# Plain fp32 second-block projections, read straight from 20 landing places

### Which function is being tuned?

```python
def second_block(x, ...):
    xn = rms_norm_2(x, norm1_g)
    proj = xn @ w_in + b_in
    ...
    conv_out = conv_group(conv_in, conv_dw_w, conv_dw_b, conv_ln_g, conv_ln_b)
    attn_out = swa_group(q, k, v, positions, q_norm_g, k_norm_g, attn_sinks)
    mixed = jnp.concatenate([conv_out, attn_out], axis=-1)
    x = x + mixed @ w_out
    x = x + peer(rms_norm_2(x, norm2_g), peer_w_q, peer_sub_keys, peer_u, peer_v)

def peer(xn, peer_w_q, peer_sub_keys, peer_u, peer_v):
    qh = (xt @ peer_w_q).reshape(T, PEER_HEADS, 2, PEER_HALF)
    sub = jnp.einsum("thpc,hpnc->thpn", qh, peer_sub_keys).astype(jnp.float32)
    v1, i1 = lax.top_k(sub[:, :, 0], PEER_TOPK)
    v2, i2 = lax.top_k(sub[:, :, 1], PEER_TOPK)
    ...
    u_sel = jnp.take(peer_u, ec, axis=0)
    ...
    v_sel = jnp.take(peer_v, ec, axis=0)
```

### Which lines change?

The second block's 116 units are no longer split. TensorE waits for a unit's arrival and multiplies it as plain fp32. Activations keep one fp32 copy; a matmul uses 64 or 32 columns of the array, and consecutive matmuls go to consecutive column groups (two groups of 64, or four of 32) and to the matching partitions of one bank; `turn_rows` adds the groups. The memory of the split parts becomes 12 more landing places, filled two by one transfer, so there are 20. The keys' and values' units are multiplied in plain fp32 into one half of a bank, and `add_halves` goes. All conversions and splits placed among the second block's other work are gone.

```diff
+LAST_RING = 20
+def last_pos(g):
...
+def in_pairs(g):
+    return g >= B2 and last_pos(g) >= RAW2
+def arrival(g):
+    if in_pairs(g):
+        return RAW2 + (last_pos(g) - RAW2) // 2
+    return raw_slot(B2 + last_pos(g) if g >= B2 else g)
 FILL = []
 for _g in range(UNITS):
-    FILL.append(1 + sum(raw_slot(_k) == raw_slot(_g) for _k in range(_g)))
+    FILL.append(1 + sum(arrival(_k) == arrival(_g) for _k in range(_g)) // (2 if in_pairs(_g) else 1))
...
+        spare_w, spare_more = view(under_w_, 0, 2, RING, SLOT), view(arena, MORE_W, 2, W2 - RING, SLOT)
         more_w = view(more_w_, 0, 2, W2 - RING, SLOT)
 
+        def pair_of(g):
+            s = slot_of(B2 - W2 + (last_pos(g) - RAW2) // 2, W2)
+            return spare_w[:, :, s, :] if s < RING else spare_more[:, :, s - RING, :]
         def raw_of(g):
-            s = raw_slot(g)
+            if in_pairs(g):
+                return pair_of(g)[:, last_pos(g) % 2, :]
+            s = raw_slot(B2 + last_pos(g) if g >= B2 else g)
             return raw[:, s, :] if s < RING else more_raw[:, s - RING, :]
...
+        spare_in, landed = s_x + [s_lr, s_par], [32] * 4 + [64, 16]
+        assert len(spare_in) == (LAST_RING - RAW2) // 2
+        def arrival_sem(g):
+            n = arrival(g)
+            return w_in[n] if n < RAW2 else spare_in[n - RAW2]
+        def arrived_at(g):
+            n = arrival(g)
+            return 16 * FILL[g] + (landed[n - RAW2] if n >= RAW2 else 0)
...
-                if before is not None:
+                if in_pairs(g):
+                    if last_pos(g) % 2 == 0:
+                        sp.wait_ge(w_used, g + 2 - LAST_RING if g >= B2 + LAST_RING
+                                   else B2 - W2 + (g - B2 - RAW2) // 2 + 1)
+                        sp.dma_start(pair_of(g), A[name][j:j + 2].rearrange("j p n -> p j n"))\
+                            .then_inc(arrival_sem(g), 16)
+                    return
+                if g >= B2 + LAST_RING:
+                    sp.wait_ge(w_used, g + 1 - LAST_RING)
+                elif before is not None:
                     if before == G0 - 1 and g >= G0 + RING:
                         sp.wait_ge(w_used, before + 1)
                     else:
                         wait_split(sp, before)
-                sp.dma_start(raw_of(g)[:, 0:width], A[name][j, :, 0:width]).then_inc(w_in[raw_slot(g)], 16)
+                sp.dma_start(raw_of(g)[:, 0:width], A[name][j, :, 0:width]).then_inc(arrival_sem(g), 16)
...
-            def rows_unit(b, g, pair, k0, cols, first, last):
-                wait_split(pe, g)
-                out = bank(b)[0:2 * (cols.stop - cols.start), :]
+            def arrived(g):
+                pe.wait_ge(arrival_sem(g), arrived_at(g))
+            def rows_unit(b, g, x, k0, cols, at, steps=DT):
+                arrived(g)
+                n = cols.stop - cols.start
+                groups = P // n
                 for k in range(SLOT // ROW):
-                    still = pair[:, :, k0 + k, cols].rearrange("p n t -> p (t n)")
-                    for part, w in enumerate((w_hi(g), w_lo(g))):
-                        ins = pe.matmul(out, still, w[:, k * ROW:(k + 1) * ROW],
-                                        start=first and k == part == 0, stop=last and k == part == 1)
+                    rows = slice((at + k) % groups * n, (at + k) % groups * n + n)
+                    ins = pe.matmul(bank(b)[rows, :], x[:, k0 + k, cols], raw_of(g)[:, k * ROW:(k + 1) * ROW],
+                                    start=at + k < groups, stop=at + k >= steps - groups)
                 ins.then_inc(w_used, 1)
+            def full_tile(b, g, x):
+                for n in range(2):
+                    arrived(g + n)
+                    for c in range(UKT):
+                        ins = pe.matmul(bank(b)[:, 0:N1], raw_of(g + n)[:, c * P:(c + 1) * P], x[:, UKT * n + c, :],
+                                        start=n == c == 0, stop=n == 1 and c == UKT - 1)
+                    ins.then_inc(w_used, 1)
...
-                                    ROWS[0:2 * width, n % 2, c * P:(c + 1) * P], JOIN[width][0:2 * width, :],
+                                    ROWS[:, n % 2, c * P:(c + 1) * P], JOIN[width],
...
-                    pair_unit(2 + n, B2 + 6 * WT + 2 * n + k, U2HL, UKT * k, first=k == 0, last=k == 1,
-                              cols=slice(0, N1)).then_inc(w_used, 1)
-                    if n == k == 0:
-                        turn_rows(5, 4, OWN, P)
+                full_tile(2 + n, B2 + 6 * WT + 2 * n, U2)
...
-            pe.wait_ge(ml_ready, 2 + WT + 1)
+            pe.wait_ge(ln_out, WT)
             for j in range(DT):
-                rows_unit(j // 4, O2 + j, MIX2, WT + 2 * (j % 4), own, j % 4 == 0, False)
+                rows_unit(j // 4, O2 + j, MIX2, WT + 2 * (j % 4), own, 2 * (j % 4))
...
-            converted = [B2 + W2]
-            def convert_to(n):
-                for g in range(converted[0], min(B2 + n, UNITS)):
...
-            def keep_rows(n, b, rows):
+            def keep_rows(n, b, done, scale=1.0):
 
 
                 if n >= 2:
                     act.wait_ge(rows_turned, n - 1)
-                if n == 0:
-                    act.wait_ge(row_rstd, 1)
-                rstd_of = {2 * NCV: ROW_RSTD[:, 0:1], 2 * OWN: ROW_RSTD[0:2 * OWN, 1:2]}[rows] if n < 6 else 1.0
-                act.activation(ROWS[0:rows, n % 2, :], bank(b)[0:rows, :], ACT.Identity if n < 6 else ACT.Copy,
-                               scale=rstd_of).then_inc(rows_kept, 1)
-            convert_to(SQUARES_AFTER + W2)
+                act.wait_ge(w_used, done)
+                act.activation(ROWS[:, n % 2, :], bank(b), ACT.Identity if n < 6 else ACT.Copy, scale=scale)\
+                    .then_inc(rows_kept, 1)
...
-            split_up_to = [B2 + W2 - 1]
-            def split_to(n):
-                for g in range(split_up_to[0], min(B2 + n, UNITS)):
-                    if low_maker(g) == "dve":
-                        split(g)
-                split_up_to[0] = B2 + n
-            split_to(SQUARES_AFTER + W2)
...
-                pairs = ident[0:2 * n, 0:2 * n].rearrange("p (t n) -> p n t", n=2)
-                dve.tensor_tensor(JOIN[n][0:2 * n], pairs[:, 0], pairs[:, 1], ALU.add)
+                dve.tensor_reduce(JOIN[n], ident.rearrange("p (n t) -> p t n", t=n), AX, ALU.add)
...
-            add_halves(VT2, 3, N1)
-            link(add_halves(QKB[:, NQ:NQK], 2, N1))
-            dve.tensor_tensor(VT2, VT2, rstdN, ALU.mult)
-            link(dve.tensor_tensor(QKB[:, NQ:NQK], QKB[:, NQ:NQK], rstdN, ALU.mult))
+            dve.tensor_tensor(VT2, bank(3)[:, 0:N1], rstdN, ALU.mult)
+            link(dve.tensor_tensor(QKB[:, NQ:NQK], bank(2)[:, 0:N1], rstdN, ALU.mult))
```

More of the change, by code:

```diff
@@ L111, in raw_slot @@
     return slot_of(g, RAW2)
+LAST_RING = 20
+def last_pos(g):
+    return (g - B2) % LAST_RING
 def last_in_slot(g, late):
@@ L322, in build @@
         raw_ = ctx.enter_context(sb("raw", RING * SLOT))
+        with sb("under_w", 2 * RING * SLOT) as under_w_:
+            pass
         wh_ = ctx.enter_context(sb("wh", RING * SLOT, F32R))
@@ L480, in place @@
             return view(arena, at, *shape)
-        U2HL = view(uhl_, 0, DT, N1, 2).rearrange("p c t n -> p n c t")
-        MIX2, XNHL = (view(uhl_, D + OWN * P + n * 2 * DT * OWN, DT, OWN, 2).rearrange("p c t n -> p n c t")
-                      for n in range(2))
+        U2 = view(under_, 0, DT, N1)
+        MIX2 = view(under_, D + OWN * P, DT, OWN)
         PROD = view(xT_, 0, WT // 2, OWN, CONV_K)
@@ L496, in build @@
         CV, SG, HP = place(2 * WT, NCV), place(WT, NCV), place(WT, NCV)
-        CONV, CMID, CSQ, CACT = (place(WT, OWN) for _ in range(4))
+        CONV, CMID, CSQ = (place(WT, OWN) for _ in range(3))
         VT2, VB = place(N1), place(2 * P)
@@ L707, in _ @@
             splits(G0, B2 - G0)
-            splits(B2, W2)
             pool.wait_ge(w_used, B2)
             pool.dma_start(CONS2[:, :], A["con2"]).then_inc(s_con2, 16)
-            splits(B2 + W2, 2 * UKT)
             pool.wait_ge(x_own, 1)
             pool.dma_start(KEYS, A["keys"]).then_inc(s_con, 16)
-            splits(B2 + W2 + 2 * UKT, UNITS - B2 - W2 - 2 * UKT)
             pool.wait_ge(conv_done, 1)
-            wait_split(pool, UNITS - 2)
+            pool.wait_ge(w_used, BASE["out2"])
             pool.memset(XN_T[2 * OWN:P, :].bitcast(F32), 0.0).then_inc(zeroed, 1)
@@ L1131, in _ @@
                     if b == 0:
-                        pe.wait_ge(u_ready, 2 * DT + 2 * k + 2)
+                        pe.wait_ge(uh_ready, 4 + 2 * k + 2)
                     if b == 2 and k == 0:
                         pe.wait_ge(rstd_ready, 5)
-                    rows_unit(b, B2 + UKT * b + k, U2HL, 2 * k, late_conv, k == 0, k == UKT - 1)
+                    rows_unit(b, B2 + UKT * b + k, U2, 2 * k, late_conv, 2 * k)
                     if b == 0 and k == SQUARES_AFTER:
@@ L1145, in _ @@
                 for k in range(UKT):
```

(124 more changed lines are left out.)

### What did one profiled run look like?

How to read it: one execution, slowest core, us unless ns; L and a number is a source line. 1 busy time by engine, 2 the same in 40 slices (tenths; PEclk the granted TensorE clock), 3 DMA queues, 4 the chain that set the end, 5 groups by cost and what they waited for, 6 DMA issues and landing times.

```text
span 1645.4 us, 26313 instructions; the slowest of 8 cores (1626.7 to 1645.4 us)
## 1 busy us (share of the span) xinstructions
PE 1431.6 (87%) x10712; PEld 1184.6 (72%) x10712; DVE 1053.0 (64%) x1448; ACT 798.1 (49%) x1218; POOL 885.0 (54%) x455
## 2 busy tenths in 40 slices
PE   5999999998888899999999999999866867477777
PEld 4887878787776889999999999999643534222222
DVE  5442667766464886666666658777898787733334
ACT  5435565545443456555555555555654656310000
POOL 2457644323446556555555555777766487533230
PEclk9999999989999999999999999999877898789999
DMA  7766534331001678777777776888876696299997
GB/s 230 206 198 197 181 117 128 124 111 45 28 16 47 205 225 284 252 252 255 255 258 253 252 243 205 261 271 248 273 250 216 195 299 208 84 329 344 333 340 252
DMA packets 92136, 348.40 MB, mean 212 GB/s; under 512 B 10816, under 2 KB 15056, under 8 KB 83696
## 3 DMA queue, kind: packets, MB, share of 16 engines
q1 hardware_dynamic: 76912, 272.25, 51.0%
q0 software_dynamic: 11936, 72.11, 13.5%
q10 hardware_dynamic: 3168, 2.36, 0.6%
HBM read 345.62 MB, written 1.05 MB: 211 GB/s over the span
## 4 chain that ended last, share of the span: by engine, by line
PE 57%; DVE 22%; DMA 12%; ACT 3%; issue 3%; POOL 3%; SPq 0%; ACTq 0%; DVEq 0%; POOLq 0%
PE ps L761 28%; PE ps L763 12%; DMA arena<-v,raw 10%; DVE wl L1710 6%; PE ps L748 4%; PE ps L1012 3%; DVE more_w L1710 2%; PE ps L816 2%; POOL wl L633 2%; PE ps L1277 1%; ACT wh L1307 1%; DMA xT<-x 1%; DVE arena L2304 1%; DVE xT L2131 1%; PE ps L1111 1%
## 5 line engine op out<-in xcount | busy, mean ns | idle before, releaser
L633 POOL TENSOR_TENSOR wl<-raw,wh 128x1024 fp32r<-128x1024 f32 x143 | 363.4, 2546 | 332.5 <-ACT wh L1307 331.6
L761 PE MATMUL ps<-uhl,wh 128*128 128x320 f32 (+2 forms) x1504 | 423.2, 362 | 28.9 <-DVE uhl L1691 20.4
L1307 ACT ACTIVATE wh<-raw 128x1024 fp32r<-128x1024 f32 (+1 forms) x266 | 271.7, 1042 | 204.8 <-PE ps L763 91.2
L763 PE MATMUL ps<-uhl,wl 128*128 128x160 f32 (+2 forms) x1504 | 368.8, 245 | 0.0
L761 PEld LDWEIGHTS ps<-uhl,wh 128*128 128x128 f32 x1504 | 290.4, 193 | 38.7 <-issue 21.4
L763 PEld LDWEIGHTS ps<-uhl,wl 128*128 128x128 f32 x1504 | 295.1, 196 | 0.4 <-issue 0.2
L1710 DVE TENSOR_TENSOR wl<-raw,wh 128x1024 fp32r<-128x1024 f32 (+1 forms) x123 | 235.5, 1920 | 34.9 <-ACT wh L1307 34.8
L633 POOL TENSOR_TENSOR wl<-arena,wh 128x1024 fp32r<-128x1024 f32 x64 | 169.8, 2656 | 100.3 <-ACT wh L1307 100.2
L1307 ACT ACTIVATE wh<-arena 128x1024 fp32r<-128x1024 f32 (+1 forms) x128 | 128.6, 1026 | 85.0 <-PE ps L763 57.8
L2304 DVE SCALAR_TENSOR_TENSOR arena<-arena,ps 128x2048 f32<-128x2048 f32 x32 | 73.2, 2287 | 132.2 <-DMA arena<-v,raw 132.2
L1710 DVE TENSOR_TENSOR wl<-arena,wh 128x1024 fp32r<-128x1024 f32 (+1 forms) x64 | 139.8, 2190 | 9.7 <-ACT wh L1307 9.7
(11 more groups left out here) (395 smaller groups left out, 2835.1 us busy)
## 6 DMA issues: line engine op xcount, KB each, us to landing
raw<-w_gu SPq DMA_DIRECT2D x88, 512.0 KB, 5.0
arena<-w_gu SPq DMA_DIRECT2D x88, 512.0 KB, 4.9
raw<-w_z SPq DMA_DIRECT2D x54, 512.0 KB, 4.2
raw<-w_qkv SPq DMA_DIRECT2D x48, 512.0 KB, 5.0
raw<-w_out SPq DMA_DIRECT2D x48, 512.0 KB, 4.6
raw<-w_down SPq DMA_DIRECT2D x40, 512.0 KB, 5.1
arena<-w_down SPq DMA_DIRECT2D x40, 512.0 KB, 5.1
raw<-w_in SPq DMA_DIRECT2D x28, 512.0 KB, 5.5
```

The lines of the kernel that those rows point to most:

```text
L633: pool.tensor_tensor(w_lo(g)[:, 0:width], raw_of(g)[:, 0:width], w_hi(g)[:, 0:width].bitcast(F32), ALU.subtract).then_inc(lo_by["pool"], 1)
L761: pe.matmul(bank(b)[:, at:at + 2 * n].rearrange("p (n t) -> p n t", n=2), w_hi(g)[:, tile_c], pair[:, :, k0 + c, cols], start=first and c ...
L763: ins = pe.matmul(bank(b)[:, at:at + n], w_lo(g)[:, tile_c], pair[:, 0, k0 + c, cols], start=False, stop=last and c == kt - 1, skip_group_ ...
L1307: act.activation(w_hi(g)[:, 0:width], raw_of(g)[:, 0:width], ACT.Copy).then_inc(hi_ready, 1)
```

### What were the times without the change?

| | |
|---|---|
| median of 3 runs | 1643.39 us (1637.89 to 1747.28) |
| profiled execution, span | 1645.4 us |
| spans of the 8 cores in it | 1626.7 to 1645.4 us |
| TensorE, VectorE, ScalarE, GpSimd busy | 87%, 64%, 49%, 54% |
| mean granted TensorE clock of that core | 0.943 |
| `rows_unit` matmuls (L1111) of that core | first at 1163.6 us, last at 1415.6 us |
| bytes moved over the span | 348.40 MB, mean 212 GB/s |

### What happened to the run time?

New time over old: 0.9545, so faster.

The changed kernel takes 1566.61 us (median of 4 runs, 1563.62 to 1570.93) against 1643.18 us (median of 4): a ratio of 0.9545, 95% interval 0.9518 to 0.9571. It is 4.6% faster, some 75 us. Some executions of each kernel run in a slower state, with a lower granted clock on one die; the ratios compare the fast runs alone, so they differ a little from the quotients of the medians. The profiled execution's slowest core has a span of 1561.7 us.

What follows compares the result with a forecast made beforehand. Transfers were to bound the second block's stage: 190 us for 58 MB plus 5 us of stops, about 195 us, 57 less. 1643 - 57 is 1586; a few us at the start make 1584 us, range 1562 to 1610.

Steps and rivals of the forecast that it cites:

- VectorE's splits set the pace before: Second block's 116 units: VectorE's back-to-back splits, 3.3 us per second unit, set 2.17 us a unit; TensorE needs only 1.07.
- Column groups overlap: Second block's fp32 matmuls: groups overlap, so a unit takes about 0.9 us on two groups, 0.5 to 0.8 on four.
- The strongest way to the other side: Second block: groups don't overlap or the clock falls to half; stage 247 us, kernel 1638 us, no faster.
- Transfers set the pace after: Second block's stage after the change: transfers, at 1.72 us a unit of 0.524 MB, set the pace, not TensorE.
- The rate of the transfers: Second block's weight loads: 305 GB/s, from readings of 313 and 296 GB/s.
- The sum: Second block's stage: 58 MB or 190 us of transfers plus 5 us for stops, about 195 us, 57 us less.
- Five us for TensorE's stops: Second block: 5 us added for TensorE's stops that some 34 us of lead from twenty places doesn't cover.
- A few us at the start: Second block's start no longer waits for splits: a few us gained, taking the forecast from 1586 to 1584 us.
- Selection and gathers unchanged: After the second block's stage: selection and gathers stay as they were, with no gain or loss.

### Why was the prediction right, and where it missed?

**The cause of the gain.** The kernel is 4.6% faster (0.9545, interval 0.9518 to 0.9571) because the second block's stage of 116 weight units no longer waits for VectorE and GpSimd to make low parts of the weights, and goes at the pace of the transfers instead: 174 us on the slowest core, with the transfer engines 98% busy, in place of 252 us at 71%. In the kernel before, low parts for only 64 of a unit's 1024 columns brought 45 of the 75 us; so the splitting time is the main cause. The changed kernel with 8 landing places instead of 20 is 64 us faster than before. So plain fp32 straight from the landed weights, with no conversion, brings some 19 us on top of cheap splits, and the 12 further places some 11 us. From the intervals I estimate these two at 12 and 8 us either way. The stage itself, by the median of the eight cores, says the same: 250 us before, 206 with cheap splits, 189 with plain fp32 and 8 places, 177 with 20.

**VectorE's splits set the pace before: right in the main.** The prediction read this off a chain of back-to-back splits of 3.3 us by VectorE. Cheap splits by VectorE and GpSimd together bear it out for the greater part; VectorE's alone were not tried. The 3.3 us were the long ones: the 46 splits that VectorE made from 1210 us on took 2.6 us on average. Part of the rest lay in the order of the work: with splits of 0.22 us a load still waited up to 11.6 us for one, as the splits stood behind conversions, and these behind the attention's small steps.

**Column groups overlap: right, with one size missed.** The prediction took 0.9 us a unit on two groups and 0.5 to 0.8 us on four from eight small matmuls on four groups. Measured were 0.91, and 0.53 where two units had landed; a unit that came alone took 1.05, more than forecast, which cost nothing seen here as TensorE was then waiting for transfers anyway. The strongest way to the other side was that the groups don't overlap or that the clock falls to half, at 1638 us. With the groups used one after another the same matmuls took 0.90 us each within a group, TensorE was busy for 188 of the stage's 200 us, and the kernel took 1593.39 us, still faster than before (0.9671), because the groups overlap where they change; no run had them fully serial. The clock did not fall to half either: it was 0.87 over the changed kernel's stage, and 0.76 or more in every 20 us of it.

**Transfers set the pace after: right.** With half the bytes and the same matmuls the stage took 135 us and the kernel 1525.12 us in the one run made, and TensorE waited for no transfer.

**The rate of the transfers: the term that was mis-sized.** The sum was 58 MB at 305 GB/s, 190 us. The bytes were right (57.8 MB), the rate was 332 GB/s, so 174 us. 305 was a mean of 313 and 296 GB/s from stretches in which the transfer engines were busy for 94% and 87%; divided by these shares, the same two readings give 333 and 340 GB/s. A rate at partial load was taken for the rate at full load. This is 16 us, by far the largest part of the miss of 17 (1584 forecast, 1566.61 measured). The five us below make the stage's error 21 us on the slowest core, whose stage was the shortest of the eight; against their median of 177 us it is 18. The two us that the sum took off for the start go the other way.

**Five us for TensorE's stops: not needed.** The loads never stopped for them: transfers were at 98% over the whole stage. With 8 places TensorE's stop in the norm of queries and keys did leave a gap of 9.6 us in which no load was issued; 20 places, some 32 us of lead at 1.6 us a unit, bridged it.

**A few us at the start: not shown.** On the slowest cores the stage's first matmul came at 1163.6 us before and at 1162.9 us after. But the cores of one execution differ by 15 to 19 us in this, and their medians are 1154 and 1149 us, so a gain of a few us can be neither shown nor ruled out.

**Selection and gathers unchanged: right.** From the start of the last projection matmul to the first gather of the chain it took some 17.4 us before and after. From there to the end the slowest cores took 212.5 and 207.6 us, but these are different cores. From the last projection matmul's start to the end the eight cores took 226.6 to 230.4 us before and 222.4 to 229.2 us after, with medians of 229 and 228 us: the 5 us between the slowest cores lie within the spread.

### What carries over to other kernels?

A stage's transfers cost bytes over the rate at full load; divide a window's GB/s by its busy share before using it. Here this gives 322 to 325 GB/s from the stages of the kernel before (229 at 0.71), of cheap splits (271 at 0.84) and of 8 places (299 at 0.92), within 3% of the 332 measured at 0.98; with rows half as long it gives 310 (220 at 0.71). A stretch at 98% or more is surer. Where an engine prepares streamed weights, count what it prepares per unit and also what stands before that work in its program order, since a landing place is held until both are done. With few stationary columns, plain fp32 on alternating column groups took TensorE 0.53 to 0.91 us a unit where the split in two took four matmuls and 1.07 us. Without splits, the landing places have to cover TensorE's longest stop: 20 did here, 8 (some 13 us of lead) did not.

### What did the runs show of the hardware that was not expected?

- Eight cores at once each held 324 to 332 GB/s over their own stage, transfer engines 98 or 99% busy: 332 GB/s over 174 us in the one shown, steady within 323 to 335 in every 20 us window from 1160 to 1320 us. On the Trainium skill's page "HBM Reference", section "Specifications (TRN2)", about 358 GB/s is effective per core; the trace stays 7% below it.
- The depth of the queue changed the time of one transfer far more than the rate: a 512 KB load of `w_in` landed, by the median, in 5.5 us before, in 11.7 us with 8 places always refilled and in 20.0 us with 20, at 229, 299 and 332 GB/s over the stage, or 323, 325 and 339 when divided by the busy share.
- TensorE overlaps across a change of column group even without alternating: 16 matmuls and a turn in 11.6 us, where 16 x 0.9 and a turn of 1.0 are 15.4 us.
- The granted clock was 0.76 from 1300 to 1340 us in the changed kernel, with TensorE busy for 14.55 of the first 20 us, after two waits of 2.1 and 2.2 us for transfers; from 1315 to 1327 us records of 592 ns took 1061 to 1063 ns, the lower of the two levels (1.2 GHz for 2.4). It cost nothing that can be seen, as TensorE waited for transfers again afterwards, 0.8 us at 1333 and 1.6 us at 1336 us.
